# mLSTM mixer: gates, log-gates and their running sums per unit of 256 tokens instead of per chunk of 128

### What does this kernel compute?

```python
def mlstm_mixer(x, w_in, b_gates, head_norm, w_out):      # x: [4, 4096, 1024], 4 heads, dqk 128, dv 256
    proj = x @ w_in                                        # q, k, v, output gate, 4 + 4 gate columns
    ...
    log_i = proj[..., i3:i4].astype(jnp.float32) + bg[:MLSTM_HEADS]
    log_f = jax.nn.log_sigmoid(proj[..., i4:].astype(jnp.float32) + bg[MLSTM_HEADS:])
    ...
    def step(carry, xs):                                   # scan over chunks
        C, n, m = carry
        qb, kb, vb, li, lf = xs
        b = jnp.cumsum(lf, axis=-1)
        logD = b[..., :, None] - b[..., None, :] + li[..., None, :]   # causal part only
        ...
        num = jnp.einsum('bhts,bhsv->bhtv', sk, vb) + sc[..., None] * jnp.einsum('bhtd,bhdv->bhtv', qb, C)
        den = jnp.sum(sk, axis=-1) + sc * jnp.einsum('bhtd,bhd->bht', qb, n)
        hb = num / jnp.maximum(jnp.abs(den), jnp.exp(-m_t))[..., None]
        ...                                                # C, n decay and take up k, v of the chunk
    hs = hs * lax.rsqrt(jnp.mean(hs * hs, axis=-1, keepdims=True) + EPS) * head_norm
    return (hs.reshape(bsz, s, MLSTM_V) * o_gate) @ w_out

x = x + mlstm_mixer(rmsnorm(x, ...));      x = x + conv_ffn(rmsnorm(x, ...))
x = x + short_conv_mixer(rmsnorm(x, ...)); x = x + conv_ffn(rmsnorm(x, ...)); return rmsnorm(x, ...)
```

### What does the change do?

The buffers of the gates are held per unit (two sets, by the unit's parity) and not per chunk. `G(U)` does the gate matmuls of all chunks of the unit (the same 8 per chunk), each chunk into 8 columns of its own, and then one bias add, one exponential and one logarithm for the unit; `CS(U)` does one running-sum matmul and one total matmul over the 8 (first unit: 12) columns, three vector operations, one exponential and one cast for the unit. The other functions read slices of the unit's `E` and `eb`. `G(U+1)` is called in the chunk before the last of unit U, `CS(U+1)` in the last chunk of unit U; before, both were called once in every chunk, for a later chunk. The separate `G(1)` ahead of the loop is gone, since `G(0)` does all three chunks. The columns of bank 7 are moved apart, and the scheduler is told 0.18 us for each matmul of `CS` instead of 0.026.

```diff
-        small = [dict(gl=bm.f(8), e4=bm.f(4), l4=bm.f(4), A=bm.f(12), E=bm.f(12), eb=bm.b(4), ssr=bm.f(4)) for _ in range(2)]
+        NG = [12, 8]
+        gate = [dict(gl=bm.f(2 * m), e4=bm.f(m), l4=bm.f(m), A=bm.f(3 * m), E=bm.f(3 * m), eb=bm.b(m)) for m in NG]
+        ssr = [bm.f(4) for _ in range(2)]
...
-        def G(c):
-            P.lbl = "G(%d)" % c
+        def small(c):
             U, lc = chunks[c]
-            pr, cp = U % 2, c % 2
-            sm = small[cp]
-            for kc in range(KC):
-                MM(banks[7][:, 256:264], xn[pr][:, kc, lc:lc + 128], Wg[:, kc, :], kc == 0, kc == KC - 1, ["xn%d_%d" % (pr, kc), "w_g"], ["B7"])
-            TT(sm["gl"], banks[7][:, 256:264], vec[:, V_BG:V_BG + 8], ALU.add, ["B7", "vec"], ["gl%d" % cp])
-            ACT(sm["e4"], sm["gl"][:, 4:8], AF.Exp, ["gl%d" % cp], ["e4%d" % cp], scale=-1.0)
-            ACT(sm["l4"], sm["e4"], AF.Ln, ["e4%d" % cp], ["l4%d" % cp], bias=1.0)
-            if c == 0:
-                TS(sm["l4"], sm["l4"], vec[:, V_PM:V_PM + 1], ALU.mult, ["l4%d" % cp, "vec"], ["l4%d" % cp])
-
-        def CS(c):
-            P.lbl = "CS(%d)" % c
-            cp = c % 2
-            sm = small[cp]
-            A = sm["A"]
-            MM(banks[7][:, 264:268], tri, sm["l4"], True, True, ["cft", "l4%d" % cp], ["B7"])
-            MM(banks[7][:, 268:272], ones_f, sm["l4"], True, True, ["cf", "l4%d" % cp], ["B7"])
-            TT(A[:, 0:4], sm["gl"][:, 0:4], banks[7][:, 264:268], ALU.add, ["gl%d" % cp, "B7"], ["A%d" % cp])
-            TS(A[:, 4:8], banks[7][:, 264:268], -1.0, ALU.mult, ["B7"], ["A%d" % cp], s2=-LNS, op1=ALU.add)
-            TS(A[:, 8:12], banks[7][:, 268:272], -1.0, ALU.mult, ["B7"], ["A%d" % cp])
-            ACT(sm["E"], A, AF.Exp, ["A%d" % cp], ["E%d" % cp])
-            CP(sm["eb"], sm["E"][:, 0:4], ["E%d" % cp], ["eb%d" % cp])
+            g, x, w = gate[U % 2], 4 * (lc // 128), 4 * len(units[U]["lcs"])
+            return dict(a=g["E"][:, x:x + 4], b=g["E"][:, w + x:w + x + 4], t=g["E"][:, 2 * w + x:2 * w + x + 4], eb=g["eb"][:, x:x + 4],
+                        E="E%d" % (U % 2), ebk="eb%d" % (U % 2), ssr=ssr[c % 2])
+
+        def G(U):
+            P.lbl = "G(%d)" % U
+            pr, g, lcs = U % 2, gate[U % 2], units[U]["lcs"]
+            m = len(lcs)
+            for x, lc in enumerate(lcs):
+                for kc in range(KC):
+                    MM(banks[7][:, 256 + 8 * x:264 + 8 * x], xn[pr][:, kc, lc:lc + 128], Wg[:, kc, :], kc == 0, kc == KC - 1,
+                       ["xn%d_%d" % (pr, kc), "w_g"], ["B7"])
+            gl3 = k3(g["gl"][:, 0:8 * m], m)
+            TT(gl3, k3(banks[7][:, 256:256 + 8 * m], m), bcm(vec[:, V_BG:V_BG + 8], m, 8), ALU.add, ["B7", "vec"], ["gl%d" % pr])
+            ACT(k3(g["e4"][:, 0:4 * m], m), gl3[:, :, 4:8], AF.Exp, ["gl%d" % pr], ["e4%d" % pr], scale=-1.0)
+            ACT(g["l4"][:, 0:4 * m], g["e4"][:, 0:4 * m], AF.Ln, ["e4%d" % pr], ["l4%d" % pr], bias=1.0)
+            if U == 0:
+                TS(g["l4"][:, 0:4], g["l4"][:, 0:4], vec[:, V_PM:V_PM + 1], ALU.mult, ["l4%d" % pr, "vec"], ["l4%d" % pr])
+
+        def CS(U):
+            P.lbl = "CS(%d)" % U
+            pr, g, m = U % 2, gate[U % 2], len(units[U]["lcs"])
+            w = 4 * m
+            A, l4 = g["A"], g["l4"][:, 0:4 * m]
+            cu, to = banks[7][:, 280:280 + w], banks[7][:, 292:292 + w]
+            MM(cu, tri, l4, True, True, ["cft", "l4%d" % pr], ["B7"], cost=0.18)
+            MM(to, ones_f, l4, True, True, ["cf", "l4%d" % pr], ["B7"], cost=0.18)
+            TT(k3(A[:, 0:w], m), k3(g["gl"][:, 0:8 * m], m)[:, :, 0:4], k3(cu, m), ALU.add, ["gl%d" % pr, "B7"], ["A%d" % pr])
+            TS(A[:, w:2 * w], cu, -1.0, ALU.mult, ["B7"], ["A%d" % pr], s2=-LNS, op1=ALU.add)
+            TS(A[:, 2 * w:3 * w], to, -1.0, ALU.mult, ["B7"], ["A%d" % pr])
+            ACT(g["E"][:, 0:3 * w], A[:, 0:3 * w], AF.Exp, ["A%d" % pr], ["E%d" % pr])
+            CP(g["eb"][:, 0:w], g["E"][:, 0:w], ["E%d" % pr], ["eb%d" % pr])
...
-            TT(k3(Vs[cp][:, 512 * half:512 * half + 512], 2), k3(banks[bk][:], 2), bcl(small[cp]["E"][:, 2 * half:2 * half + 2], 2, 256),
-               ALU.mult, ["B%d" % bk, "E%d" % cp], ["v%d_%d" % (cp, half)])
+            TT(k3(Vs[cp][:, 512 * half:512 * half + 512], 2), k3(banks[bk][:], 2), bcl(small(c)["a"][:, 2 * half:2 * half + 2], 2, 256),
+               ALU.mult, ["B%d" % bk, small(c)["E"]], ["v%d_%d" % (cp, half)])
...
-            TT(k3(kwt[cp], 4), k3(bankbf[7][:, 0:512], 4), bcl(small[cp]["E"][:, 8:12], 4, 128), ALU.mult, ["B7", "E%d" % cp], ["kw%d" % cp])
+            TT(k3(kwt[cp], 4), k3(bankbf[7][:, 0:512], 4), bcl(small(c)["t"], 4, 128), ALU.mult, ["B7", small(c)["E"]], ["kw%d" % cp])
...
-                o = banks[7][:, 272 + h:273 + h]
-                MM(o, SmT[cp][:, h * 128:(h + 1) * 128], small[cp]["eb"][:, h:h + 1], True, False, ["SmT%d" % cp, "eb%d" % cp], ["B7"])
+                o = banks[7][:, 304 + h:305 + h]
+                MM(o, SmT[cp][:, h * 128:(h + 1) * 128], small(c)["eb"][:, h:h + 1], True, False, ["SmT%d" % cp, small(c)["ebk"]], ["B7"])
...
         KT(0)
         S(0)
-        G(1)
...
-            if nxt is not None:
-                CS(nxt)
+            if last_in_U and U + 1 < NU:
+                CS(U + 1)
             SCL(c)
             HST(c)
...
-            if c + 2 < NCH:
-                G(c + 2)
+            if lc == units[U]["lcs"][-2] and U + 1 < NU:
+                G(U + 1)
...
```

More of the change, by code:

```diff
@@ L769, in SSQ @@
             cp = c % 2
-            sm = small[cp]
-            TT(dab, banks[7][:, 272:276], sm["E"][:, 4:8], ALU.mult, ["B7", "E%d" % cp], ["dab"])
+            sm = small(c)
+            TT(dab, banks[7][:, 304:308], sm["b"], ALU.mult, ["B7", sm["E"]], ["dab"])
             STT(dab, dab, -1.0, dab, ALU.mult, ALU.max, ["dab"], ["dab"])
@@ L774, in SSQ @@
             P.add("dve", lambda e: e.reciprocal(out=dab, in_=dab), ["dab"], ["dab"])
-            TT(d2, dab, sm["E"][:, 4:8], ALU.mult, ["dab", "E%d" % cp], ["d2"])
+            TT(d2, dab, sm["b"], ALU.mult, ["dab", sm["E"]], ["d2"])
             for h in range(4):
@@ L799, in DC @@
             cp = c % 2
-            E = small[cp]["E"]
+            sm = small(c)
             bks = [6, fbank()]
@@ L807, in DC @@
                 bk = bks[h // 2]
-                STT(C_f[:, h * 256:(h + 1) * 256], C_f[:, h * 256:(h + 1) * 256], E[:, 8 + h:9 + h], banks[bk][:, (h % 2) * 256:(h % 2 + 1) * 256],
-                    ALU.mult, ALU.add, ["Cf%d" % h, "E%d" % cp, "B%d" % bk], ["Cf%d" % h])
+                STT(C_f[:, h * 256:(h + 1) * 256], C_f[:, h * 256:(h + 1) * 256], sm["t"][:, h:h + 1], banks[bk][:, (h % 2) * 256:(h % 2 + 1) * 256],
+                    ALU.mult, ALU.add, ["Cf%d" % h, sm["E"], "B%d" % bk], ["Cf%d" % h])
         def CB(c):
@@ L818, in NN @@
             for h in range(4):
-                MM(banks[7][:, 276 + h:277 + h], kwt[cp][:, h * 128:(h + 1) * 128], small[cp]["eb"][:, h:h + 1], True, True,
-                   ["kw%d" % cp, "eb%d" % cp], ["B7"])
+                MM(banks[7][:, 308 + h:309 + h], kwt[cp][:, h * 128:(h + 1) * 128], small(c)["eb"][:, h:h + 1], True, True,
+                   ["kw%d" % cp, small(c)["ebk"]], ["B7"])
         def NU_(c):
@@ L824, in NU_ @@
             cp = c % 2
-            TT(n_f, n_f, small[cp]["E"][:, 8:12], ALU.mult, ["nf", "E%d" % cp], ["nf"])
-            TT(n_f, n_f, banks[7][:, 276:280], ALU.add, ["nf", "B7"], ["nf"])
+            TT(n_f, n_f, small(c)["t"], ALU.mult, ["nf", small(c)["E"]], ["nf"])
+            TT(n_f, n_f, banks[7][:, 308:312], ALU.add, ["nf", "B7"], ["nf"])
             CP(n_bf, n_f, ["nf"], ["nbf"])
```

### What did one profiled run look like?

One profiled execution on the slowest core, in us unless ns is written; L12 is line 12 of the kernel. 1 busy time (PEld: TensorE's weight loads), 2 busy tenths in 40 slices (PEclk: granted clock), 3 DMA queues, 4 the chain that ended last, 5 costly groups with the idle time before them and its releaser, 6 DMA issues.

```text
span 1574.8 us, 30018 instructions; the slowest of 8 cores (1569.2 to 1574.8 us)
## 1 busy us (share of the span) xinstructions
PE 1532.1 (97%) x9961; PEld 920.4 (58%) x9961; DVE 1174.3 (75%) x2276; ACT 808.1 (51%) x1626; POOL 405.2 (26%) x447
## 2 busy tenths in 40 slices
PE   6998999999999999999999999999999999999996
PEld 3566787886555555555555555555555555555553
DVE  4547776666898777878788755588887788878786
ACT  4437766557654443535476322345653444444676
POOL 3220030000523222212345200222421222222464
PEclk9999999999999999999999999999999999999998
DMA  9990000005701600800700520610600500800115
GB/s 147 189 216 2 2 2 1 2 2 82 115 7 22 100 1 2 121 1 1 108 1 1 68 41 1 96 26 1 92 10 1 86 16 1 120 1 1 42 45 129
DMA packets 51736, 74.86 MB, mean 48 GB/s; under 512 B 1408, under 2 KB 39808, under 8 KB 51584
## 3 DMA queue, kind: packets, MB, share of 16 engines
q0 software_dynamic: 37248, 55.61, 23.7%
q1 hardware_dynamic: 14336, 17.33, 4.4%
HBM read 120.16 MB, written 8.39 MB: 82 GB/s over the span
## 4 chain that ended last, share of the span: by engine, by line
PE 93%; DVE 2%; ACT 2%; issue 1%; DMA 1%; POOL 0%; DVEq 0%; ACTq 0%; POOLq 0%
PE B L337 92%; ACT SC L353 1%; PE B L341 1%; DMA RA<-l_w_in 1%; DVE CX L367 1%; DVE SC L367 1%; DVE SC L357 0%; DVE X L357 0%; ACT L353 0%; ACT B L353 0%; DVE X L367 0%; ACT RA L353 0%; DVE RA L357 0%; POOL X L374 0%; POOL RA L374 0%
## 5 line engine op out<-in xcount | busy, mean ns | idle before, releaser
L337 PE MATMUL B<-CX,RA 128*128 128x413 bf16 (+3 forms) x5760 | 987.7, 324 | 8.2 <-DVE SC L367 3.5
L337 PEld LDWEIGHTS B<-CX,RA 128*128 128x128 bf16 x5760 | 559.0, 98 | 384.7 <-issue 17.8
L367 DVE SCALAR_TENSOR_TENSOR SC<-B,vecs,SC 128x411 f32<-128x411 f32 (+1 forms) x880 | 551.9, 643 | 78.2 <-ACT SC L353 40.5
L353 ACT ACTIVATE SC<-B,vecs 128x411 f32<-128x411 f32 (+2 forms) x448 | 308.8, 693 | 420.0 <-PE B L337 416.9
L357 POOL TENSOR_TENSOR SC<-SC 128x411 bf16<-128x411 bf16 (+8 forms) x339 | 322.7, 955 | 691.7 <-ACT SC L353 382.6
L337 PE MATMUL B<-SC,RA 128*128 128x411 bf16 (+3 forms) x2372 | 425.2, 328 | 0.0
L357 DVE TENSOR_TENSOR X<-X,B 128x411 f32<-128x411 f32 (+3 forms) x436 | 250.4, 582 | 107.0 <-PE B L337 102.5
L337 PEld LDWEIGHTS B<-SC,RA 128*128 128x128 bf16 x2372 | 230.5, 98 | 162.7 <-issue 0.7
L353 ACT ACTIVATE SC<-SC 128x411 bf16<-128x411 f32 (+9 forms) x485 | 195.8, 417 | 51.9 <-DVE SC L367 40.4
L353 ACT ACTIVATE SC<-B 128x512 bf16<-128x512 f32 (+8 forms) x128 | 67.3, 526 | 156.8 <-PE B L337 152.4
L353 ACT ACTIVATE SC<-X 128x411 bf16<-128x411 f32 (+7 forms) x168 | 95.8, 589 | 47.4 <-DVE X L357 28.5
(11 more groups left out here) (73 smaller groups left out, 684.3 us busy)
## 6 DMA issues: line engine op xcount, KB each, us to landing
RA<-l_w_up POOLq DMA_DIRECT2D x10, 1536.0 KB, 20.0
RA<-l_w_down POOLq DMA_DIRECT2D x5, 1536.0 KB, 32.1
RA<-l_w_in POOLq DMA_DIRECT2D x7, 1024.0 KB, 17.3
X<-xm SPq DMA_DIRECT2D x7, 1024.0 KB, 17.7
RA<-l_w_up POOLq DMA_DIRECT2D x4, 1280.0 KB, 17.6
RA<-l_w_in POOLq DMA_DIRECT2D x2, 2048.0 KB, 37.3
X<-xp POOLq DMA_DIRECT2D x7, 512.0 KB, 12.6
y<-X SPq DMA_DIRECT2D x2, 1644.0 KB, 9.0
```

The costliest lines, as they stand in the source:

```text
L337: P.add("pe", lambda e: e.matmul(out, lhsT=lhsT, rhs=rhs, start=start, stop=stop), reads, writes, cost=cost or max(0.026, free(out) / 2400.0))
L353: P.add("act", lambda e: e.activation(out=out, in_=in_, func=func, **kw), reads, writes, cost=cost, table=table, glue=glue)
L367: P.add("dve", lambda e: e.scalar_tensor_tensor(out=out, in0=in0, scalar=scalar, in1=in1, op0=op0, op1=op1), reads, writes, cost=0.16 + 0. ...
```

### What were the times without the change?

| | before |
|---|---|
| time, median of 3 | 1576.16 us (1576.03 to 1576.34) |
| profiled execution | 1576.36 us; span of its slowest core 1574.8 us |
| TensorE (PE) busy | 1532.1 us, 97% |
| VectorE (DVE) busy | 1174.3 us, 75% |
| ScalarE (ACT) busy | 808.1 us, 51% |
| GpSimd (POOL) busy | 405.2 us, 26% |
| chain that ended last | PE 93%, DVE 2%, ACT 2%, issue 1%, DMA 1% |

### What was predicted before the run?

The prediction took TensorE (PE) to bound the kernel where the change acts. From 1576.2 us it took 3.3 us for the pairs and 0.3 us for waits, giving 1572.6 us, range 1569.5 to 1576.4.

### What happened to the run time?

About level: a run takes 0.34% less time than it did.

| | before | after |
|---|---|---|
| time, median | 1576.57 us | 1571.46 us |
| ratio, 95% interval | | 0.9966 (0.9955 to 0.9977) |
| profiled execution | 1576.36 us | 1570.73 us |
| span of its slowest core | 1574.8 us | 1569.1 us |
| instructions | 30018 | 29814 |

The kernel became faster by 0.34%, about 5.4 us of the time before. (The medians are over all executions, disturbed ones among them; the ratio is not, and the rest of the text goes by the ratio and by stretches of the traces.)

What follows compares the result with a forecast made beforehand.

Steps and rivals of the forecast that it cites:

- 9 x 0.37 = 3.3 us off PE: Mixer's running sums: 17 pairs become 8, so nine pairs at 0.37 us each leave PE, 3.3 us in all.
- A unit's 8 columns cost next to nothing more: Running-sum pairs on PE: 8 columns instead of 4 should cost next to nothing.
- The gate projections stayed as they were: Gate matmuls on PE in the mixer: unchanged, 8 matmuls per chunk.
- Neither DVE nor ACT sets the pace; 0.3 to 0.5 us of waits close: Mixer: small operations go, 7 us on DVE, 5 to 6 us on ACT; only 0.3 to 0.5 us of PE waits close.
- the scheduler orders everything anew and 5 us come back: Each of 17 chunks waits 0.3 us longer for bank 7 or evictions: about 1578 us; chance of slower 0.09.

### Why was the prediction right, and which of its terms had the wrong size?

**The main cause.** The kernel is bound by TensorE, and the change takes nine of 17 pairs of f32 running-sum matmuls off it. Taking these nine pairs out of the kernel before, with its order of instructions and all its vector and scalar operations kept, shortened the mixer's stretch (first projection matmul to last state matmul, 286.4 us) by 2.4 us with 0.5 us of stand-in matmuls in their place: the pairs are worth 2.9 us. Issuing them again in the changed kernel, with its order kept, lengthened the stretch from 282.5 to 286.0 us and took the whole gain back (ratio to the kernel before 0.9993, 0.9981 to 1.0005). The measured change is a ratio of 0.9966 (0.9955 to 0.9977), about 5.4 us; the forecast was 1572.6 us, that is 3.6 us, and 1571.5 us were measured. Between equal events of the same core 4.9 us are seen, 3.9 in the mixer and 0.9 in the passage to the FFN (from the last state matmul to the load of weights behind the first FFN group, 121.4 us before).

**"9 x 0.37 = 3.3 us off PE": right, a little too large.** The price was read from start to next start of one pair, which was the right way (the records' own 227 ns overlap). But only five of the nine pairs stood together and cost 0.36 to 0.37 us; four had another matmul between their halves and cost 0.28 us, each half 0.14 us. Together 2.9 us.

**"A unit's 8 columns cost next to nothing more": right.** A pair of 8 columns holds PE for 0.36 us, as one of 4 columns. The gate projections stayed as they were in number, 136 records in the mixer on either side. But their price fell, which the forecast didn't have: from start to next start, idle time left out, they hold PE for 3.9 us before and 3.4 us after. At a few places of the kernel before, the work behind a group of eight begins late, after the change behind a group of sixteen it doesn't. Core 1, before and after:

```profile
152.37 0.34 PE L337 MATMUL B<-RA,CX 128*128 128x8 bf16 x8
152.68 0.69 PE L337 MATMUL B<-SC 128*128 128x256 bf16 x6
```

```profile
136.36 0.55 PE L337 MATMUL B<-RA,CX 128*128 128x8 bf16 x16
136.77 0.38 PE L337 MATMUL B<-RA,SC 128*128 128x256 bf16 x2
```

Eight take 0.31 us there, and sixteen 0.41 us. The 3.4 us stayed with the pairs, the small operations or both issued again, so these 0.5 us belong to the grouping and its order. PE counts as busy in them, and a view of its waits doesn't show them.

**"Neither DVE nor ACT sets the pace; 0.3 to 0.5 us of waits close": the mechanism was right, its size too small.** DVE has 45 operations fewer in the mixer's stretch and is 5.0 us less busy there (the forecast said 7 us, from the number of operations times the duration of one). Nine sets of small operations issued again in the changed kernel, with its order kept, cost 1.1 us, 0.5 us of it in the first unit, where the repeats stand in one chain as they don't in the kernel before. So they are worth 0.6 to 1.1 us. A small operation of 4 to 24 columns takes 0.15 to 0.22 us, hardly more for more columns, and all of PE's waits in the mixer are for ACT and DVE; an engine that is 67% busy, as DVE is there, still ends a wait now and then.

**What the sum didn't have: the new order.** With 2.9 us for the pairs and 0.6 to 1.1 us for the small operations, 0.9 to 1.4 us of the 4.9 are left for it; as each price was measured in one order only, this split is an estimate. Most of that is the passage to the FFN, 0.9 us shorter. It stayed at 120.5 us with all the work issued again, and at 121.4 us with the pairs taken out of the kernel before; so it belongs to the order. Before, the last chunk's eight transposes stood in one block and went at the pace of ACT's evictions, a pair of transposes every 0.36 us. Timeline of PE, core 1, before:

```profile
388.12 1.37 PE L341 MATMUL B<-cbs,RA 128*128 128x128 bf16 x8 [0.62 <-ACT RA L353]
389.54 1.58 PE L337 MATMUL B<-CX,RA 128*128 128x413 bf16 x8
```

and after:

```profile
388.08 0.27 PE L341 MATMUL B<-cbs,RA 128*128 128x128 bf16 x2
388.19 0.34 PE L337 MATMUL B<-CX,RA 128*128 128x413 bf16 x1
388.37 0.28 PE L341 MATMUL B<-cbs,RA 128*128 128x128 bf16 x2
388.48 0.52 PE L337 MATMUL B<-CX,RA 128*128 128x413 bf16 x2
```

Before, eight transposes hold PE for 389.54 - 388.12 = 1.42 us, 0.33 us of it idle. After, two take 0.11 us (388.08 to 388.19) and useful FFN matmuls run while ACT prepares the next two: 0.44 us for the eight. That is 1.0 us won. It isn't the whole account. The passage in full, core 1, before and after:

```profile
379.00:500.47 121.47, 117.50 (x696) 66.16 (x695) 107.96 (x193) 71.79 (x127) 41.50 (x43) 1.00 0.30 46
```

```profile
376.30:496.80 120.50, 116.12 (x694) 66.06 (x693) 106.46 (x193) 70.90 (x126) 40.35 (x43) 1.00 0.31 46
```

PE idles 4.0 us before and 4.4 us after; without the 0.33 us inside the block, idle time elsewhere grew by 0.7 us. 0.3 us of matmuls moved from the passage into the mixer's stretch. 1.0 - 0.7 + 0.3 leaves 0.3 us of the 0.9. They lie in the other matmuls, above all the norm matmuls, which hold PE for 0.22 us each on average before and 0.17 us after. All this was read from the traces; no run tested the block by itself.

**The rival, "the scheduler orders everything anew and 5 us come back": it didn't happen, but it was a real risk.** The blocks of gate matmuls did no harm: PE's 0.8 us of waiting ahead of them went to 0.1 us, though at one place, where the kernel before has no wait, PE now waits 0.35 us ahead of a running-sum pair and 0.54 us behind it. Yet the kernel before, told only another cost figure for these matmuls, came out slower (1.0018, 1.0007 to 1.0028) with the same work: in the passage PE waited 2.54 us ahead of the transposes, and the granted clock fell to 0.77. The orders seen here are worth between 1.4 us won and 3 us lost, the same size as the change itself, and nothing in the profile of before tells the sign. That it came out as a gain is luck: the forecast had nothing for it.

In sum, 3.6 us were forecast and about 5 measured: 0.4 us less from the pairs, 0.3 to 0.8 us more from the small operations, and 0.9 to 1.4 us from a new order (the cheaper gate matmuls among it) that the sum left out. Between equal events of one core the gain is 4.9 us; the 5.4 us of the whole executions have an interval of 3.6 to 7.1 us, so the 0.5 us between the two are within the noise.

### What carries over to other kernels?

On an engine that is 97% busy, price a removed instruction from its start to the start of the next one, and look at several of its places: the same pair of small matmuls cost 0.36 us together and 0.28 us apart. Small operations off the bounding engine aren't free: nine sets of eight were worth 0.6 to 1.1 us. Where a program orders its own instructions, every change is also a draw of a new order, worth 1 us of gain in one case here and 3 us of loss in another; to know what the work is worth, repeat it or replace it inside the scheduled instruction, so that the order stays, and compare stretches between equal events of one core.

### What did the runs show of the hardware that was not expected?

**Small f32 matmuls are expensive for their columns.** One with 4 or 8 columns leaves two records, and two such matmuls hold PE for 0.36 us, where eight bf16 matmuls of eight columns take 0.20 us (the gate matmuls at 109.76 us in the kernel before; the next work begins at 109.96 us). The weight loads of the kernel before, core 1 (ns min/median/max):

```profile
L337 PEld LDWEIGHTS B<-SC,cfs x132: 186/192/337, 23.5 to 363.1; 128*128 128x128 f32 x132
...
L337 PEld LDWEIGHTS B<-CX,SC x68: 95/98/98, 110.1 to 378.9; 128*128 128x128 bf16 x68
```

The Trainium skill, page "TensorE: Matmul & The Clock Gate", section "Weight-path perf modes — Fast Weight Load (FWL) and DoubleRow", says that the fast weight load is on only when the input type is not FP32, and gives it about twice the speed as measured; the trace agrees, 192 ns against 98 ns.

**A small operation's time hardly depends on its columns.** The bias add, whose operand comes from PSUM, took 164 ns for 8 columns, 171 for 16 and 183 for 24. The exponential of the factors, which reads SBUF, took 208 ns for 12 columns and 217 for 24. The Trainium skill, page "VectorE: DVE Perf Modes", section "The TRN2 errata — SBUF-src ops pay a fixed extra latency per instruction", has many small tiles pay a fixed cost each and a large one pay it once; the trace agrees in this, with 208 and 217 ns.

**The same wait, two clocks.** In the changed kernel with the old cost figure, PE waited 2.57 us on core 0 and 2.56 us on core 1 at the same place of the passage. On core 0 the granted clock then was 0.70 and 0.63 over the next 5 us (a mix of its two levels, 2.4 and 1.2 GHz); on core 1 the same eight matmuls kept their full speed. Timeline of core 0 and, in the second fence, its stretches (the clock is the number ahead of the last two):

```profile
384.32 2.22 PE L337 MATMUL B<-CX,RA 128*128 128x413 bf16 x8 [2.57 <-DVE SC L367]
```

```profile
384.30:386.30 2.00, 1.98 (x8) 0.96 (x9) 1.97 (x5) 2.00 (x6) 1.11 (x1) 0.70 0.00 0
386.30:389.30 3.00, 3.00 (x17) 1.78 (x16) 2.74 (x5) 2.81 (x5) 2.19 (x3) 0.63 0.00 0
```

and of core 1:

```profile
385.35 1.58 PE L337 MATMUL B<-CX,RA 128*128 128x413 bf16 x8 [2.56 <-DVE SC L367]
```

Of the eight cores of this kernel, five (0 and 2 to 5) show a granted clock of 0.91 between 380 and 400 us and took 120.7 to 121.0 us for the passage to the FFN; the other three show 1.00 and took 120.2 us. The changed kernel, whose longest wait there is 1.92 us, takes 120.5 or 120.6 us on all of them. In the kernel before, core 2 alone took 1 us longer than the others, and its granted clock is 0.96 between 360 and 400 us, where the others show 1.00.
